# Two fused blocks on one core: shorter reciprocal roots, spare weight buffers at the second block's heads, and all instruction orders placed anew

### What is the reference?

```python
# first block, per layer
h = rms(x, norm_g[l]); proj = h @ w_in[l]          # 1024 -> 9304 columns
y_a = gla(...)  * silu(gz)     # gated linear attention ("decay output"), _rms of its output by head
y_b = dsa(...)  * silu(bz)     # top-128 of scored keys, softmax attention over them
y_c = diff(...) * silu(cz)     # difference of two softmaxes, _rms by head
merged = sum(sigmoid(gate[b]) * (y[b] @ w_br[l, b]) for b in (a, b, c))
x = x + merged @ w_out[l]

# _gla's end
o = jnp.einsum('bnchk,nbhkv->bnchv', q, states)
o = _rms(o, norm_g)            # o * rsqrt(mean(o*o) + 1e-6) * gain

# second block, per layer
h = rms_norm(x, norm1) * (1 + scale1) + shift1
proj = h @ w_in                # pooling input, queries, keys, values, gates
mix = concat(pool_mixer(u), nsa_mixer(q, k, v, gates)) @ w_out
x = x + gate1 * mix
h2 = rms_norm(x, norm2) * (1 + scale2) + shift2
x = x + gate2 * (square(relu(h2 @ w_ff1)) @ w_ff2)   # 4096 wide
```

### What does the change do?

It does four things. The Newton steps are replaced by two forms: `rsqrt_wide` has a guess and three steps without the separate halving, and `rsqrt_short` a guess and two steps of a cubic form, with its constants folded into the first operation. The decay output's mean square is summed by ScalarE's accumulator, and its root is multiplied together with the gate, straight from PSUM, in one operation by head; its gain moves into the turn that follows. The last quarter of `ek` and the last quarter of `ev` (for the high part, the last two) get weight buffers of their own, outside the rings, and the compression weights are loaded after `ek`'s last quarter. `FIRST`, `SECOND` and `MOVED` are written anew; these several hundred lines are left out below.

```diff
+SHORT = 9.0 / 64.0
+SPARE_LOW = {("ek", 3): 0, ("ev", 3): 1}
+SPARE_HIGH = {("ek", 3): 0, ("ev", 2): 1, ("ev", 3): 2}
+
+def slots(stream, ring, spare):
+    slot, prev, holder, n = [], [], {}, 0
+    for g, (u, q) in enumerate(stream):
+        k = ring + spare[u["name"], q] if (u["name"], q) in spare else n % ring
+        slot.append(k)
+        prev.append(holder.get(k) if k < ring else None)
+        holder[k] = g
+        n += k < ring
+    return slot, prev
...
+        spare_raw, spare_low = [region(0, 2, 512, of=yarena), region(36, 2, 512)], [yTh[:, 0:2], extra[:, 0]]
+        spare_high = [yTh[:, 2:4], extra[:, 1], extra[:, 2]]
...
                 u, q = stream[g]
-                if g >= RING:
-                    sp.wait_ge(product, at("used", g - RING))
-                slot = g % RING
+                slot, into = low_slot[g], raw_at(g)
+                if slot >= RING:
+                    spare_free(sp, u["l"], u["name"])
+                elif low_prev[g] is not None:
+                    sp.wait_ge(product, at("used", low_prev[g]))
...
-            def rsqrt(y, v, room=None, *keys):
+            def rsqrt_wide(y, half, root, *keys):
+
+                m, n = half.shape[0], half.shape[-1]
+                tmp = nsm[0:m, 3, 0:n]
+                dve.tensor_scalar(root.bitcast(I32), half.bitcast(I32), -0.5, float(0x5f3759df - (1 << 22) - (1 << 31)),
+                                  ALU.mult, ALU.add).then_inc(dve_result, mark(dve_result))
+                dve.wait_ge(dve_result, now(dve_result))
+                for r in range(3):
+                    dve.tensor_tensor(tmp, root, half, ALU.mult).then_inc(dve_result, mark(dve_result))
+                    dve.wait_ge(dve_result, now(dve_result))
+                    dve.tensor_tensor(tmp, tmp, root, ALU.mult).then_inc(dve_result, mark(dve_result))
+                    dve.wait_ge(dve_result, now(dve_result))
+                    dve.scalar_tensor_tensor(y if r == 2 else root, tmp, -1.5, root, ALU.add, ALU.mult)\
+                        .then_inc(dve_result, mark(dve_result, *(keys if r == 2 else ())))
+                    dve.wait_ge(dve_result, now(dve_result))
+
+            def rsqrt_short(y, v, *keys):
 
                 m, n = v.shape[0], v.shape[-1]
-                half, tmp, root = nsm[0:m, 2, 0:n], nsm[0:m, 3, 0:n], y if room is None else room[:, 0:n]
+                root, tmp, ratio = nsm[0:m, 1, 0:n], nsm[0:m, 2, 0:n], nsm[0:m, 3, 0:n]
                 dve.tensor_scalar(root.bitcast(I32), v.bitcast(I32), -0.5, float(0x5f3759df), ALU.mult, ALU.add)\
                     .then_inc(dve_result, mark(dve_result))
                 dve.wait_ge(dve_result, now(dve_result))
-                dve.tensor_scalar(half, v, -0.5, None, ALU.mult).then_inc(dve_result, mark(dve_result))
-                dve.wait_ge(dve_result, now(dve_result))
-                for r in range(3):
-                    dve.tensor_tensor(tmp, root, half, ALU.mult).then_inc(dve_result, mark(dve_result))
-                    dve.wait_ge(dve_result, now(dve_result))
-                    dve.tensor_tensor(tmp, tmp, root, ALU.mult).then_inc(dve_result, mark(dve_result))
-                    dve.wait_ge(dve_result, now(dve_result))
-                    dve.scalar_tensor_tensor(y if r == 2 else root, tmp, 1.5, root, ALU.add, ALU.mult)\
-                        .then_inc(dve_result, mark(dve_result, *(keys if r == 2 else ())))
+                for r in range(2):
+                    dve.tensor_tensor(tmp, root, root, ALU.mult).then_inc(dve_result, mark(dve_result))
+                    dve.wait_ge(dve_result, now(dve_result))
+                    dve.scalar_tensor_tensor(ratio, tmp, SHORT ** r, v, ALU.mult, ALU.mult).then_inc(dve_result, mark(dve_result))
+                    dve.wait_ge(dve_result, now(dve_result))
+                    dve.scalar_tensor_tensor(tmp, ratio, -10.0 / 3.0, ratio, ALU.add, ALU.mult)\
+                        .then_inc(dve_result, mark(dve_result))
+                    dve.wait_ge(dve_result, now(dve_result))
+                    dve.scalar_tensor_tensor(y if r == 1 else root, tmp, 5.0, root, ALU.add, ALU.mult)\
+                        .then_inc(dve_result, mark(dve_result, *(keys if r == 1 else ())))
                     dve.wait_ge(dve_result, now(dve_result))
...
                 elif kind == "scale":
                     _, stage, pair = step
-                    v, y, w = nsm[:, 0, 0:2], nsm[:, 1, 0:2], nsm[:, 2, 0:2]
                     for k in range(2):
                         dve.wait_ge(act_result, at("ss", stage, 2 * pair + k))
-                    dve.tensor_scalar(v, stat[:, 7, 2 * pair:2 * pair + 2], 1.0 / D, EPS, ALU.mult, ALU.add)\
-                        .then_inc(dve_result, mark(dve_result))
-                    dve.wait_ge(dve_result, now(dve_result))
-                    dve.tensor_scalar(y.bitcast(I32), v.bitcast(I32), -0.5, float(0x5f3759df), ALU.mult, ALU.add)\
-                        .then_inc(dve_result, mark(dve_result, *[("guess", step, 0, k) for k in range(2)]))
-                    for r, three in enumerate((3.0, 12.0, 768.0)):
-                        for k in range(2):
-                            one = slice(k, k + 1)
-                            dve.wait_ge(dve_result, at("guess", step, r, k))
-                            dve.tensor_scalar(w[:, one], y[:, one], y[:, one], v[:, one], ALU.mult, ALU.mult)\
-                                .then_inc(dve_result, mark(dve_result, ("ratio", step, r, k)))
-                        for k in range(2):
-                            one = slice(k, k + 1)
-                            dve.wait_ge(dve_result, at("ratio", step, r, k))
-                            dve.tensor_scalar(y[:, one], w[:, one], -three, y[:, one], ALU.add, ALU.mult)\
-                                .then_inc(dve_result, mark(dve_result, ("guess", step, r + 1, k)))
-                    dve.wait_ge(dve_result, at("guess", step, 3, 0))
-                    dve.tensor_scalar(nsm[:, 3, 0:1], y[:, 0:1], -1.0 / 8192.0, None, ALU.mult)\
-                        .then_inc(dve_result, mark(dve_result, ("root", step)))
+                    v, y = nsm[:, 0, 0:2], stat[:, 7, 4 + 2 * pair:6 + 2 * pair]
+                    dve.tensor_scalar(v, stat[:, 7, 2 * pair:2 * pair + 2], 1.0 / D / SHORT ** 2, EPS / SHORT ** 2,
+                                      ALU.mult, ALU.add).then_inc(dve_result, mark(dve_result))
+                    dve.wait_ge(dve_result, now(dve_result))
+                    rsqrt_short(y, v, ("root", step))
                     t = 2 * pair + 1
-                    dve.wait_ge(dve_result, at("guess", step, 3, 1))
-                    dve.tensor_scalar(xn[:, t % 2], xm[:, t], y[:, 1:2], -1.0 / 8192.0, ALU.mult, ALU.mult)\
+                    dve.tensor_scalar(xn[:, t % 2], xm[:, t], y[:, 1:2], None, ALU.mult)\
...
-                        r = nsm[:, 1, 0:4].unsqueeze(2).to_broadcast([P, 4, P])
-                        dve.tensor_tensor(y3, y3, r, ALU.mult)\
...
-                    if m == "a":
-                        g = glag[:, l].unsqueeze(1).to_broadcast([P, 4, P])
-                        dve.tensor_tensor(y3, y3, g, ALU.mult).then_inc(dve_result, mark(dve_result, ("y_tok", l, m, t)))
+                        rsqrt_wide(nsm[:, 1, 0:4], half, ps[:, bank_of.get((("gla_out", l, t), 0), 0), 256:260])
+                        for h in (0, 2, 1, 3):
+                            part, b, z = gla_head(step, h)
+                            dve.scalar_tensor_tensor(part, b, nsm[:, 1, h:h + 1], z, ALU.mult, ALU.mult)\
...
-                        for y, b, _ in y_parts(step):
-                            ins = act.activation(y, b, ACT.Square)
+                        for h in range(4):
+                            y, b, _ = gla_head(step, h)
+                            ins = act.activation(y, b, ACT.Square, accum_out=stat[:, 6, 4 * t + h:4 * t + h + 1])
```

More of the change, by code:

```diff
@@ L95 @@
 FIRST = """
[L96 to L110, removed]
@@ L146 @@
[L146 to L149, removed]
+topk.1.0 iq.0.0 iq.0.1 iq.0.2 q_turn.b.2 iq.1.0 iq.1.1 iq.1.2 iq.0.3 iq.1.3 q_turn.b.3 small.0.0 bk.0.0/
@@ new lines @@
+decay3.0 gz.1.0 topk.3.5 topk.3.6 decay3.1 topk.3.7 decay3.2 state.0 topk.3.8 decay3.3 gz.0.1 gz.0.2 gz.1.1
+gz.0.3 state.1 gz.1.2 y_tok.a.0 state.2 gz.1.3 state.3 gla_out.0 bz.0.0 bz.0.1 bz.1.0 gla_out.1 bz.1.1/
+y_tok.a.1 y_turn.a.0 topk.3.9 topk.3.10 topk.3.11 bz.0.2 gla_out.2 y_tok.a.2 bz.0.3 bz.1.1 y_turn.a.1 bz.1.2
+y_tok.a.3 topk.3.12 bz.1.3 y_turn.a.2 gla_out.3 gate00.0.0 gate00.0.1 topk.3.13 gate00.0.2 gate00.1.0
+gate00.1.1/ logit_exp.b.0.0 y_turn.a.3 gate00.0.3 gate00.1.1 gate00.1.2 logits.b.0.0 logit_exp.b.0.1
@@ new lines @@
+logits.b.0.1 prob.b.0.0 gate00.1.3 logit_max.b.0.0 br00.0.0 br00.1.0 br00.0.1 gate01.0.0 logits.b.0.2 gate01.0.1
+br00.1.1 gate01.0.2 logits.b.0.3 logit_max.b.0.1 topk.3.14 gate01.1.0 gate01.1.1 gate01.0.3 prob.b.0.1
```

(128 more changed lines are left out.)

646 lines of the change are left out of this document (316 added, 330 removed).

### What does the profiler show before the change?

How to read it: one execution, slowest core, us unless ns; L and a number is a source line. 1 busy time by engine, 2 the same in 40 slices (tenths; PEclk the granted TensorE clock), 3 DMA queues, 4 the chain that set the end, 5 groups by cost and what they waited for, 6 DMA issues and landing times.

```text
span 2482.5 us, 35348 instructions
## 1 busy us (share of the span) xinstructions
PE 2413.4 (97%) x12171; PEld 1936.5 (78%) x12171; DVE 1490.2 (60%) x2963; ACT 935.1 (38%) x1691; POOL 791.7 (32%) x1748
## 2 busy tenths in 40 slices
PE   6999999999999999999999999999998999999999
PEld 5777878788877777877888668888878857888887
DVE  5487553664438755356368747566678774744557
ACT  4433343432443324344234744322223573332221
POOL 4455644546545555454615310000000521000000
PEclk9999999999999999999999999999999999999999
DMA  5322433325522243322542102544543201233332
GB/s 169 92 69 86 145 94 111 94 87 185 159 79 76 86 140 107 103 93 73 177 131 89 44 18 87 185 136 144 163 138 98 82 18 46 84 100 94 94 102 85
DMA packets 132807, 258.19 MB, mean 104 GB/s; under 512 B 21994, under 2 KB 28700, under 8 KB 132636
## 3 DMA queue, kind: packets, MB, share of 16 engines
q1 hardware_dynamic: 132636, 255.94, 32.9%
HBM read 251.70 MB, written 4.21 MB: 103 GB/s over the span
## 4 chain that ended last, share of the span: by engine, by line
PE 84%; DVE 11%; ACT 2%; issue 2%; DMA 1%; DVEq 0%; SPq 0%; ACTq 0%
PE ps L1079 70%; PE ps L1033 4%; PE ps L1226 1%; PE ps L1327 1%; PE ps L1376 1%; PE ps L1141 1%; PE ps L1206 1%; DMA raw<-in_w_ff_dram 1%; PE ps L1201 1%; DVE ps L1973 1%; DVE ps L1971 1%; DVE wl L1880 1%; ACT arena L1692 1%; DVE xm L1818 1%; DVE ps L1814 1%
## 5 line engine op out<-in xcount | busy, mean ns | idle before, releaser
L1010 POOL TENSOR_TENSOR wl<-raw,wh 128x128 fp32r<-128x128 f32 (+1 forms) x1744 | 791.5, 492 | 1306.8 <-ACT wh L1397 1306.5
L1079 PE MATMUL ps<-wh,hTh 128*128 128x512 f32 (+3 forms) x1600 | 634.7, 397 | 11.1 <-DVE wl L1880 7.9
L1079 PE MATMUL ps<-wh,hTl 128*128 128x512 f32 (+3 forms) x1600 | 614.8, 384 | 0.0
L1079 PE MATMUL ps<-wl,hTh 128*128 128x512 f32 (+3 forms) x1600 | 613.7, 384 | 0.0
L1397 ACT ACTIVATE wh<-raw 128x1024 fp32r<-128x1024 f32 (+2 forms) x362 | 372.8, 1047 | 490.7 <-PE ps L1079 325.0
L1079 PEld LDWEIGHTS ps<-wh,hTh 128*128 128x128 f32 x1600 | 303.1, 189 | 82.9 <-issue 18.2
L1079 PEld LDWEIGHTS ps<-wh,hTl 128*128 128x128 f32 x1600 | 302.6, 189 | 58.0
L1079 PEld LDWEIGHTS ps<-wl,hTh 128*128 128x128 f32 x1600 | 303.5, 190 | 49.5
L1079 PE MATMUL ps<-hTh,wh 128*128 128x512 f32 (+2 forms) x704 | 260.6, 370 | 10.2 <-DVE hTl L1977 7.1
L1079 PE MATMUL ps<-hTh,wl 128*128 128x512 f32 (+2 forms) x704 | 258.4, 367 | 0.0
L1079 PE MATMUL ps<-hTl,wh 128*128 128x512 f32 (+2 forms) x704 | 258.3, 367 | 0.0
(11 more groups left out here) (275 smaller groups left out, 3128.8 us busy)
## 6 DMA issues: line engine op xcount, KB each, us to landing
raw<-in_w_in_dram SPq DMA_DIRECT2D x160, 512.0 KB, 3.6
raw<-in_w_ff_dram SPq DMA_DIRECT2D x128, 512.0 KB, 3.6
modw<-in_w_mod_dram SPq DMA_DIRECT2D x96, 512.0 KB, 4.6
raw<-in_w_br_dram SPq DMA_DIRECT2D x24, 512.0 KB, 3.7
raw<-in_w_out_dram SPq DMA_DIRECT2D x24, 512.0 KB, 3.7
xm<-in_x_dram SPq DMA_DIRECT2D x8, 512.0 KB, 5.4
raw<-in_w_out_dram SPq DMA_DIRECT2D x16, 256.0 KB, 3.9
raw<-in_w_in_dram SPq DMA_DIRECT2D x8, 408.0 KB, 3.3
```

Of the source, the lines that this page charges most:

```text
L1010: last = pool.tensor_tensor(low[part], whole[part], high[part], ALU.subtract)
L1079: last = pe.matmul(*args, start=(q == 0 and c == 0 and n_pass == 0), stop=(q == u["quarters"] - 1 and c == u["chunks"] - 1 and n_pass == 2))
```

### How long did it take before?

| | before |
|---|---|
| time, median of 3 (lowest to highest) | 2483.54 us (2481.54 to 2484.52) |
| the profiled execution's own time | 2484.43 us |
| its span in the profile | 2482.5 us |
| TensorE busy | 2413.4 us, 97% |
| VectorE busy | 1490.2 us, 60%, 2963 instructions |
| ScalarE busy | 935.1 us, 38% |
| GpSimd busy | 791.7 us, 32% |
| mean granted TensorE clock | 0.995 |
| chain that ended last | PE 84%, DVE 11%, ACT 2%, issue 2%, DMA 1% |

### Faster or slower?

New time over old: 0.9958, so close to no change.

The changed kernel takes 2473.05 us (median of four, 2471.03 to 2473.66) against 2483.48 us before: ratio 0.9958, 95% interval [0.9945, 0.997]. The profiled execution has a span of 2470.7 us, 11.8 us less than before; TensorE is busy for 2405.5 us (before 2413.4), VectorE for 1458.9 us (before 1490.2).

What follows compares the result with a forecast made beforehand. TensorE was taken as the bound, busy 2413.4 of 2482.5 us, leaving 69.1 us removable; 7 us from spare buffers plus 2 us from new orders make 9 us off 2483.5, so 2474.5 us, range 2463 to 2485.

Steps and rivals of the forecast that it cites:

- both terms of the sum: Whole kernel: 7 us from spare buffers at the second block's heads plus 2 us from new orders, 9 us off 2483.5.
- a part that was put at nothing: Decay output: some 2 us of VectorE saved eight times, but no product waits there, so no gain was counted.
- Spare buffers let the fourth weight piece be split before VectorE is taken by the head, and give back 7 us: Second block's two heads: about three quarters of 3.8 + 4.1 + 3.2 back, 8 us, less 1 us.
- a busy VectorE: Second block's heads: VectorE, busy for 18.4 of 21 us, passes the wait on, costing 1 us of the 8.
- The shorter reciprocal roots do little on the path: At a norm: old chain 2.4 us, new one ten dependent operations, again 2.3 to 2.6 us.
- The decay output loses VectorE work, but no product waits there: Decay output: loses a reduction and two passes over 512 columns, some 2 us of VectorE eight times; no product waits.
- New orders recover 2 us of the small waits: Small waits outside start and heads: new orders may recover 3 us or lose as much; put at 2 us.
- the 20 us of waits for the first rows and the first norm: At the start: about 20 us of TensorE's 69.1 us not busy, waiting for first rows and first norm.
- New static orders bring new waits: At sweeps: orders placed for durations the chip doesn't have bring six or seven new waits of 2 us.
- The strongest way to the other side: At sweeps: six or seven new 2 us waits eat the gain and more, 2489 us; chance of slower 0.12.

### Why the time was right and its reasons mostly weren't

The forecast was 2474.5 us, in 2463 to 2485 us, faster with a chance of 0.68; the kernel took 2473.05 us. The sign and the size came out, but both terms of the sum (7 us from the spare buffers, 2 us from new orders) missed what they stood for, and a part that was put at nothing wasn't nothing. That the total fits is luck.

**The main cause.** The kernel became 10.4 us faster (11.8 us between the two profiled executions) because two stretches of the orders were placed better. At the start, one VectorE operation of the first norm, on two columns, had been held for 6.20 us until GpSimd's run of 40 operations ended, and TensorE idled 5.06 us behind it. With one step moved on ScalarE in the old kernel, GpSimd's run is split, the operation takes 0.17 us, and the kernel takes 2477.49 us against 2482.80. With nothing moved and only GpSimd made to wait there, the operation takes 0.16 us and the kernel 2477.81 us. In the feed-forward stretch of the second block's first layer the new orders alone remove 4.2 us, 3.0 of them TensorE's idle time (2478.76 us against 2482.80). Both together on the old kernel, with old roots and no spare buffers, give 2473.54 us against 2484.66. In the first block the rest of the change gained and lost about as much: some 9 us won, and taken back by two new holds of VectorE, as told below.

**"Spare buffers let the fourth weight piece be split before VectorE is taken by the head, and give back 7 us": wrong.** This is the step that failed. The weight waits at the second block's two heads fell only from 3.8 to 2.9 and from 4.1 to 3.2 us, and a new wait of 1.3 us came in at each; the granted clock stayed at 0.92 and 0.91. Of the four pieces (quarters) of the unit's weights, TensorE waits for the second one, which keeps its ring buffer. At the first head its high half was there by 1266.98 us, but its low half stands behind the norm's first half in VectorE's list and was made at 1276.65 us. The fourth piece was split at 1283.93 us, not before the head but inside it, and nothing waited for it. Without the spare buffers the changed kernel gains 5.5 us from the end of the first block on, with them 5.6 us. The forecast had allowed 1 us for a busy VectorE (18.4 of 21 us, before and after). Whether an earlier place for the second piece would shorten the wait was not run.

**"The shorter reciprocal roots do little on the path": held at the norms.** At the start's second root the old form takes 2.4 us (23.51 to 25.89 us, with the start's order moved). The new one takes about 2.0 us beside an idle GpSimd (1262.11 to 1264.08 us) and 3.1 us beside a busy one (23.68 to 26.78 us), because its two-input operations grow from 0.16 to 0.38 us there; the forecast was 2.3 to 2.6 us.

**"The decay output loses VectorE work, but no product waits there": wrong.** In the kernel before, TensorE waited 3.9 us in four waits for its multiplication by the gain and 1.8 us in two for the one by the gate, all in the first block; in the changed kernel none of these is left. In the first layer, from 75 to 290 us, TensorE was idle for 3.8 us before and is never idle in the changed kernel's same stretch (70 to 279 us). How much of this the shorter decay output is worth, and how much the new orders of the first block, was not separated.

**"New orders recover 2 us of the small waits": far too small.** They recovered about 5 us at the start, which the forecast had set aside among the 20 us of waits for the first rows and the first norm, and 4.2 us in the feed-forward stretch. The 6.20 us operation stood in the timeline of the kernel before; its neighbours of the same form take 0.17 us. The forecast read TensorE's wait behind it (5.1 us) as the norm's own length.

**"New static orders bring new waits": they did, and the gain covered them.** The strongest way to the other side was six or seven new waits of 2 us. There were two of 5.3 us and two of 2.2 us. The two long ones come from the same kind of hold: in each layer of the first block the last scaling of the differential attention's probabilities took 6.68 us, while the same operation just before it took 0.88 us. With GpSimd made to wait 1.7 us at that place, the changed kernel takes 2463.87 us, against 2486.56 for the kernel before, measured beside it; so gated it wins 9.6 us in the first block beyond the start, where the changed kernel wins 0.7. So 8 us (between the profiled executions) to 9 us (between the medians) of the change's gain had been given back by these two holds.

**The mechanism.** Operations over 0.7 us too long number five in the kernel before and ten in the changed one, by 0.9 to 8.7 us each. Fourteen of the fifteen end when GpSimd's run has ended, at most 1.1 us after it; one, 0.9 us too long, ends 0.6 us ahead of it. All are VectorE operations that scale SBUF data by scalars or read two SBUF tensors. The Trainium skill, "SBUF — State Buffer", section "Who interferes with whom", says that a VectorE operation with two SBUF inputs contends with a GpSimd one that reads SBUF, that one in a two-port mode, which a scaling can enter, contends with GpSimd too, and that whichever issues first has the shared pair of ports for the whole instruction while the other blocks. The traces agree on the kinds of operation and on the common case, a delay of about 0.2 us, half of a GpSimd operation of 0.43 us. In the held cases the measurement goes further: 6.20 us are some fourteen GpSimd operations in a row, not one. That the ports do it is the skill's account; the runs show that GpSimd holds VectorE, not by what.

### What carries over to other kernels?

Before placing anything anew, list the operations that take many times what their own form takes elsewhere, and look at what ended when they ended; here one such line of 6.20 us was worth half the gain. Where GpSimd runs long unbroken series beside VectorE's short chains, let it wait for the chain's result at one piece: a wait of 1.7 us in each layer gave back two stalls of 5.3 us. A spare buffer helps only the piece that gets it: look first which piece ends the wait, and where it stands in the list of the engine that makes it. Finally, an experiment that "removes a part" can be faster for a reason elsewhere, so compare traces stretch by stretch before crediting it.

### What did the hardware show beyond that?

- Holds of VectorE by GpSimd are rare and fixed once the timing is: 5 long ones beside some 125 GpSimd runs before, and in the changed kernel the same operation was held 6.68 us in both layers, as it was with the old start put back (6.69 and 6.68 us). But without the spare buffers, with the first block's instructions unchanged and its timing shifted by 1.4 us since the start, it took 0.89 us beside a GpSimd that never paused; another scaling of the second layer was held there instead, for 6.7 us. What decides between 0.2 us and fourteen operations stays open: the operation started 0.28 us after a GpSimd instruction in both.
- Beside a running GpSimd, two-input operations on 2 to 4 columns take 0.38 instead of 0.16 us, nearly always.
- TensorE's idle time can cost twice: after 5.06 us of it the granted clock was 0.50, its lower level of 1.2 GHz, and the 16 transposes at the start took 3.68 us, against 1.97 us at a granted clock of 1.00, which is 2.4 GHz, after 1.63 us of idle time.
